# Splitting the first weight chunk into two halves, with one low half on GpSimd

**Trace summary.** The page is one execution under the profiler, slowest core; times in us unless marked ns, Lnnn a source line. Parts: engine busy times, 40 slices in busy tenths (PEclk is TensorE's granted clock), DMA queues, the critical chain, the costliest instruction groups (busy, mean ns, idle before and its releaser), DMA issues.

```text
span 764.5 us, 9665 instructions
## 1 busy us (share of the span) xinstructions
PE 714.8 (93%) x3423; PEld 599.2 (78%) x3423; DVE 531.8 (70%) x593; ACT 417.8 (55%) x454; POOL 93.9 (12%) x128
## 2 busy tenths in 40 slices
PE   3999999999999999999569999999999999978994
PEld 3888888888888888888458888888888888856783
DVE  4849486453365525844569999999999999966625
ACT  6482933452344342133237787777877778852713
POOL 2040411110011123000041100000000000004101
PEclk9999999999999999999669999999999999988998
DMA  8831314223122375243547999999999999787002
GB/s 241 272 112 56 111 56 143 92 97 110 56 82 97 125 270 169 96 181 141 190 133 307 379 408 408 415 408 418 418 416 414 417 410 415 319 307 266 5 1 110
DMA packets 57170, 173.33 MB, mean 227 GB/s; under 512 B 8080, under 2 KB 27056, under 8 KB 44720
## 3 DMA queue, kind: packets, MB, share of 16 engines
q1 hardware_dynamic: 47856, 146.67, 50.3%
q10 hardware_dynamic: 5824, 13.63, 4.8%
q0 software_dynamic: 3456, 12.58, 4.6%
HBM read 156.10 MB, written 16.78 MB: 226 GB/s over the span
## 4 chain that ended last, share of the span: by engine, by line
PE 82%; DVE 6%; DMA 4%; ACT 3%; issue 3%; POOL 1%; SPq 0%; POOLq 0%; DVEq 0%; ACTq 0%
PE bank L1629 25%; PE bank L1631 25%; PE bank L1630 25%; PE bank L1857 2%; DMA raw<-in_w_in_dram 1%; PE bank L1738 1%; PE bank L1891 1%; ACT whi L878 1%; PE bank L1726 1%; DVE wlo L1188 1%; DMA yg<-expert_out_scratch,slot_i 1%; PE bank L1782 1%; DMA h_scratch<-h 1%; PE bank L1728 1%; PE bank L1727 1%
## 5 line engine op out<-in xcount | busy, mean ns | idle before, releaser
L1188 DVE TENSOR_TENSOR wlo<-raw,whi 128x2048 fp32r<-128x2048 f32 x127 | 290.4, 2296 | 65.1 <-ACT whi L878 56.8
L878 ACT ACTIVATE whi<-raw 128x2048 fp32r<-128x2048 f32 x127 | 244.4, 1924 | 80.4 <-PE bank L1631 73.4
L1629 PE MATMUL bank<-hT_hi,whi 128*128 128x512 f32 x256 | 103.2, 403 | 4.1 <-DVE hT_lo L1212 4.1
L1629 PE MATMUL bank<-whi,XT_hi 128*128 128x512 f32 x256 | 103.9, 406 | 1.7 <-DVE XT_lo L1485 1.5
L1630 PE MATMUL bank<-hT_lo,whi 128*128 128x512 f32 x256 | 101.5, 396 | 0.0
L1631 PE MATMUL bank<-hT_hi,wlo 128*128 128x512 f32 x256 | 101.4, 396 | 0.0
L1631 PE MATMUL bank<-whi,XT_lo 128*128 128x512 f32 x256 | 101.0, 395 | 0.0
L1630 PE MATMUL bank<-wlo,XT_hi 128*128 128x512 f32 x256 | 100.9, 394 | 0.0
L1629 PEld LDWEIGHTS bank<-hT_hi,whi 128*128 128x128 f32 x256 | 49.3, 192 | 15.2 <-issue 4.5
L1629 PEld LDWEIGHTS bank<-whi,XT_hi 128*128 128x128 f32 x256 | 48.9, 191 | 11.5 <-DVE XT_lo L1485 1.9
L1631 PEld LDWEIGHTS bank<-hT_hi,wlo 128*128 128x128 f32 x256 | 49.1, 192 | 10.6
(11 more groups left out here) (261 smaller groups left out, 1245.0 us busy)
## 6 DMA issues: line engine op xcount, KB each, us to landing
raw<-in_w_exp_gate_dram SPq DMA_DIRECT2D x32, 1024.0 KB, 10.6
raw<-in_w_exp_up_dram SPq DMA_DIRECT2D x32, 1024.0 KB, 9.1
raw<-in_w_exp_down_dram SPq DMA_DIRECT2D x32, 1024.0 KB, 9.9
raw<-in_w_in_dram SPq DMA_DIRECT2D x18, 1024.0 KB, 5.3
expert_out_scratch<-Y SPq DMA_DIRECT2D x16, 512.0 KB, 5.9
gates_scratch<-stage ACTq DMA_DIRECT2D x16, 256.0 KB, 2.0
raw<-in_w_out_dram SPq DMA_DIRECT2D x4, 1024.0 KB, 5.1
raw<-in_w_ple_gate_dram SPq DMA_DIRECT2D x4, 1024.0 KB, 11.4
```

The costliest lines, as they stand in the source:

```text
L878: act.activation(whi[c % SPLIT_SLOTS][:], raw[raw_slot[c]][:], copy).then_inc(hi_ready, 1)
L1188: dve.tensor_tensor(wlo[c % SPLIT_SLOTS][:], raw[raw_slot[c]][:], whi[c % SPLIT_SLOTS][:].bitcast(F32), ALU.subtract).then_inc(lo_ready, 1)
L1629: pe.matmul(dst, lhs[0], rhs[0], start=first, stop=False)
```

**Old kernel.**

| | before |
|---|---|
| median of 3 runs | 767.25 us (766.26 to 768.66) |
| profiled execution, its own time | 766.23 us |
| its span | 764.5 us |
| PE (TensorE matmul) busy | 714.8 us, 93% of the span |
| DVE (VectorE) busy | 531.8 us, 70% |
| ACT (ScalarE) busy | 417.8 us, 55% |
| POOL (GpSimd) busy | 93.9 us, 12% |
| chain that ended last | PE 82%, DVE 6%, DMA 4%, ACT 3%, issue 3%, POOL 1% |

**Computes.**

```python
h = rms_norm(x, norm_mix[i])          # x: 1 x 512 x 1024, float32
proj = h @ w_in[i]                    # 1024 x 4608: q, k, v, xr, xg and two gates
q, k, v, xr, xg, gate_attn, gate_rnn = jnp.split(proj, SPLIT_POINTS, axis=-1)
...                                   # attention, RG-LRU, output projections
h = rms_norm(x, norm_moe[i])
x = x + hierarchical_moe(h, ...)      # 16 experts, top 2 of one group
gate = jax.nn.sigmoid(rms_norm(x, norm_ple[i]) @ w_ple_gate[i])
x = x + gate * (p[i] @ w_ple_proj[i])
return rms_norm(x, norm_final)
```

**Patch.** Chunk 0 is loaded by two transfers, of blocks 0 to 3 and 4 to 7. ScalarE makes the high part of each half when that half is in. VectorE makes only the low part of the first half; GpSimd makes that of the second, once both high halves are done. TensorE's first job starts with blocks 0 to 3 and waits for the second half ahead of block 4. Two small casts of VectorE (`before_b`, `ones_b`), which are used only in the routing, are moved from ahead of this work to behind the split of chunk 1, and TensorE's wait for them to where they are used. The load that takes chunk 0's buffer again also waits for GpSimd.

```diff
--- before.py
+++ after.py
@@ -487,6 +487,9 @@
         lo_ready = sem("lo_ready")
         w_used = sem("w_used")
         x_in = [sem(f"x_in{i}") for i in range(T)]
+        first_half_in = sem("first_chunk_half_in")
+        first_half_hi = sem("first_chunk_half_hi")
+        second_half_lo = sem("first_chunk_second_half_lo")
         params_in = sem("params_in")
         g_mix_in = sem("g_mix_in")
         g_ple_in = sem("g_ple_in")
@@ -669,6 +672,8 @@
                     sp.wait_ge(lo_ready, last + 1 + PER_IT * it)
                 elif c >= C_MORE:
                     sp.wait_ge(w_used, C_MOE)
+                if c == RAW_SLOTS:
+                    sp.wait_ge(second_half_lo, 1)
                 dst = raw[s][:].rearrange("p (k n) -> p k n", k=src.shape[1])
                 sp.dma_start(dst, src).then_inc(raw_in[s], 16)
 
@@ -686,7 +691,9 @@
                 load(c + 2, it, down[:, 0:2, :])
                 load(c + 3, it, down[:, 2:4, :])
 
-            load(0, 0, chunks[0])
+            first = raw[0][:].rearrange("p (k n) -> p k n", k=KD)
+            sp.dma_start(first[:, 0:4, :], chunks[0][:, 0:4, :]).then_inc(first_half_in, 16)
+            sp.dma_start(first[:, 4:8, :], chunks[0][:, 4:8, :]).then_inc(raw_in[0], 16)
 
             rows = [(conv_w[0].rearrange("j (m p) -> (j m) p", p=P), CW * RB)] + [
                 (t[0].rearrange("(m p) -> m p", p=P), RB) for t in (conv_b, b_rg_a, b_rg_x, rg_lambda)]
@@ -765,6 +772,9 @@
             pool.iota(token_id[:], pattern=[[P, T]], base=0, channel_multiplier=1).then_inc(consts_made, 1)
             for i in range(T):
                 root_of_ms(0, i)
+            pool.wait_ge(hi_ready, 1)
+            pool.tensor_tensor(wlo[0][:, CH // 2:], raw[0][:, CH // 2:], whi[0][:, CH // 2:].bitcast(F32),
+                               ALU.subtract).then_inc(second_half_lo, 1)
 
             for job in JOBS:
                 if job[0] == "rg":
@@ -887,7 +897,10 @@
             for i in range(T):
                 act.wait_ge(x_in[i], 16)
                 squares(0, i, x_sb[:, i, :], junk)
-            hi_part(0)
+            act.wait_ge(first_half_in, 16)
+            act.activation(whi[0][:, 0:CH // 2], raw[0][:, 0:CH // 2], copy).then_inc(first_half_hi, 1)
+            act.wait_ge(raw_in[0], 16)
+            act.activation(whi[0][:, CH // 2:], raw[0][:, CH // 2:], copy).then_inc(hi_ready, 1)
             act.wait_ge(g_mix_in, 16)
             for k in range(KD):
                 b = wait_full(act, ("hT", k))
@@ -1200,10 +1213,9 @@
                 dve.tensor_scalar(x_sb[:, i, :], x_sb[:, i, :], rstd[:, 0, i:i + 1], None, ALU.mult)\
                     .then_inc(xn_ready, 1)
 
-            dve.wait_ge(consts_made, 1)
-            dve.tensor_copy(before_b[:].bitcast(BF16), before[:]).then_inc(consts_cast, 1)
-            dve.tensor_copy(ones_b[:].bitcast(BF16), ones[:]).then_inc(consts_cast, 1)
-            lo_part(0)
+            dve.wait_ge(first_half_hi, 1)
+            dve.tensor_tensor(wlo[0][:, 0:CH // 2], raw[0][:, 0:CH // 2], whi[0][:, 0:CH // 2].bitcast(F32),
+                              ALU.subtract).then_inc(lo_ready, 1)
             for k in range(KD):
                 dve.wait_ge(hT_hi_ready, k + 1)
                 b = wait_full(dve, ("hT", k))
@@ -1214,6 +1226,9 @@
                     .then_inc(free_of(("hT", k)), 1)
 
             lo_part(1)
+            dve.wait_ge(consts_made, 1)
+            dve.tensor_copy(before_b[:].bitcast(BF16), before[:]).then_inc(consts_cast, 1)
+            dve.tensor_copy(ones_b[:].bitcast(BF16), ones[:]).then_inc(consts_cast, 1)
             b = wait_full(dve, "params")
             dve.tensor_copy(params[:], b[:, 0:(CW + 4) * RB]).then_inc(free_of("params"), 1)
             wait_read(dve, "params")
@@ -1650,7 +1665,6 @@
                     if i == T - 1:
                         ins.then_inc(full_of(("hT", k)), 1)
             hT = (hT_hi, hT_lo)
-            pe.wait_ge(consts_cast, 2)
             for job in JOBS:
                 kind = job[0]
                 if kind in ("xr", "xg", "q", "k", "g"):
@@ -1662,10 +1676,18 @@
                         c, j = chunk_of[kind, job[1]], job[2]
                     else:
                         c, j = chunk_of[kind, job[1] // 2], job[1] % 2
-                    w = chunk(c, KD)
+                    if job == JOBS[0]:
+                        pe.wait_ge(first_half_hi, 1)
+                        pe.wait_ge(lo_ready, 1)
+                        w = [t[0][:].rearrange("p (k n) -> p k n", k=KD) for t in (whi, wlo)]
+                    else:
+                        w = chunk(c, KD)
                     b = wait_free(pe, job)
                     for k in range(KD):
                         if job == JOBS[0]:
+                            if k == 4:
+                                pe.wait_ge(hi_ready, 1)
+                                pe.wait_ge(second_half_lo, 1)
                             wait_read(pe, ("hT", k))
                         ins = mm3(b[:], [t[:, k, P * j:P * j + P] for t in w], [t[:, k, :] for t in hT],
                                   k == 0, k == KD - 1)
@@ -1818,6 +1840,7 @@
             transpose_x2(1, T - 1)
             logits_of(T - 1, 1)
 
+            pe.wait_ge(consts_cast, 2)
             pe.wait_ge(both_ready, 1)
             b = wait_free(pe, "pos")
             for i in range(T + 1):
```

**Estimate beforehand.** The chain was taken as handed down from TensorE's late start, with VectorE gapless from params to xc_lo at 41.11 us. Of 2.3 us at the start, 2.1 to 2.2 reach the end: 765.1 us, range 763.9 to 766.7.

**Outcome.** The kernel needs nearly the same time, 0.41% less.

| | before | after |
|---|---|---|
| median of 22 runs each | 766.36 us (764.14 to 768.66) | 763.0 us (761.03 to 766.86) |
| ratio, with its 95% interval | | 0.9959 [0.9948, 0.997] |
| profiled execution, its own time and span | 766.23, 764.5 us | 761.03, 759.3 us |

The ratio makes the gain 0.0041 x 766.36 = 3.1 us, with an interval of 2.3 to 4.0 us.

A forecast was written before the change was run, and what follows sets the result against it.

The forecast's parts named there:

- Where the start goes: Start of kernel: high part done near 13.3 us, hT_lo from 14.0, TensorE's first product near 15.0 instead of 17.36, 2.3 us earlier.
- VectorE then bounds the stage, and none of that is kept: Behind TensorE's start: an earlier clock recovery would save over 1 us, but VectorE bounds the stage and nothing is kept.
- The low part of chunk 1 and the parameters: VectorE: chunk 1's low part near 22.2 us, two casts 0.4 us, params near 22.6 instead of 24.76.
- GpSimd off the path: Chunk 0's second low half: GpSimd takes 4.6 us, 13.3 to 17.9; TensorE's block 4 comes near 20, so no delay.
- GpSimd did not slow VectorE here: Opposite case, at hT_lo and second low half: GpSimd and VectorE slow each other on SBUF, front gives nothing, 767.8 us.

The follow-up runs named there:

- the one load: The changed kernel with chunk 0 loaded by one transfer, ScalarE still making two halves after it and GpSimd its low half: 764.61 us, ratio 0.9972 [0.9954, 0.999].

**Why the prediction came out too small.**

The prediction was 765.1 us, 2.2 us less than the 767.25 us it started from, with a range down to 763.9 us. Measured were 763.0 us, outside the range, and a gain of 3.1 us against runs of the kernel before alongside. Of the 2.1 us between 765.1 and 763.0, 0.9 us is chance in the starting point: the 767.25 us was the median of three runs, and 22 runs gave 766.36 us. The other 1.2 us is gain that was not forecast (by the medians 3.4 us instead of 2.2).

**The main cause.** TensorE's first product starts 2.4 to 2.9 us earlier (14.47 and 14.95 us in two traces, against 17.36 and 17.29), and it starts at the full clock, 2.4 GHz, where the job had begun at 1.2: a granted clock of 1.00 from 17.3 to 19.0 us, against 0.50. By the start of the attention scores, 3.2 to 3.8 us are gained (100.60 and 101.13 us, against 104.31 and 104.37), and the measured total of 3.1 us is no more and no less than that within its interval of 2.3 to 4.0 us. The clock's share is shown by one trace of the kernel before with TensorE's wait filled with repeated transposes: the product started at 16.94 us with a granted clock of 1.00, and the scores at 102.53 us, which is 1.8 us earlier, 0.4 of it by a transfer that landed sooner. Counted from TensorE's first product, the scores come after 87.0 and 87.1 us in the kernel before, after 85.6 us with the wait filled, and after 86.1 and 86.2 us in the changed kernel. So the clock alone is worth 1.4 to 1.5 us, of which the changed kernel keeps 0.8 to 0.9, on top of the 2.4 to 2.9 us of its earlier start.

**Where the start goes: right.** The prediction had ScalarE's high part of the chunk done near 13.3 us, VectorE's first low part of the activations (hT_lo, which releases TensorE) begun near 14.0 and the first product near 15.0. The second trace of the changed kernel has 13.33, 13.94 and 14.95. The first has all three about half a microsecond earlier, since the second half of the chunk was in at 11.79 us instead of 12.27. The landing of the chunk moves by this much from run to run: ScalarE began on the whole chunk at 12.20, 12.13 and 11.78 us in three traces with the old load. Two terms were a little short: half an activation took 1.06 us, not 0.96, and VectorE's low half 1.22 us, not 1.15. The sum had room for the first, as 12.20 + 0.96 is 13.16 and not 13.3.

**"VectorE then bounds the stage, and none of that is kept": wrong, and this is the step that failed.** The prediction saw that a shorter idle time might leave the clock up and save over 1 us, and then put that at nothing, since VectorE works without a gap from the copy of the parameters to the second low part of the convolution (xc_lo), which the products of the recurrent gates need. The runs show 0.8 to 0.9 us kept. Two things were overlooked. First, VectorE itself had waited 0.86 us for TensorE ahead of that copy, for the transpose of the parameters behind job 0; a faster TensorE takes that wait away. In the kernel before with the filled wait the copy came at 23.40 us instead of 24.76, of which the sooner transfer makes 0.4 and this wait the rest. In the changed kernel this wait is gone at either clock: from TensorE's first product to the copy it was 7.4 us at the old clock (24.76 - 17.36), and 15.0 + 7.4 is ahead of the 22.6 us forecast for the copy. So it is the second point that counts there. Second, ending at the same time is not the same as waiting. In the kernel before, the second xc_lo was done at 41.80 us (41.11 + 0.69), and TensorE took it up only at 42.52, after six products with the first xc_lo, which had been done since 37.79; these first gates start ScalarE's chain. There was 0.7 us of slack, and when the clock gave its 1.5 us, TensorE waited no more than 0.32 us in one trace and 0.21 in the other. From the start of the product ahead of this wait to that of the next it is 0.72 and 0.62 us, instead of 0.23, and this 0.4 to 0.5 us is most of what VectorE did take back. In the kernel before:

```profile
41.13 0.40 PE L1629 MATMUL bank<-xc_hi,wg_hi 128*128 128x512 f32 x1
...
42.52 0.40 PE L1629 MATMUL bank<-xc_hi,wg_hi 128*128 128x512 f32 x1
```

Those are the first product of the first gates and of the second. In the changed kernel, the waits of TensorE (us in total, times, longest):

```profile
PE bank L1644 <- DVE hT_lo L1224: 1.3, 1, 1.3
...
PE bank L1644 <- DVE xc_lo L1277: 0.5, 2, 0.3
```

The 0.5 us holds a second wait of 0.2 us at 74.8 us, which the kernel before has too, with 0.36 us.

**The low part of chunk 1 and the parameters: a little off.** The copy was expected near 22.6 us, 2.1 us earlier than 24.76. It came at 21.79 and 22.28 us, 3.0 and 2.5 us earlier. In the first of these traces ScalarE's high part of chunk 1 began at 17.31 us instead of 18.57, so 1.3 us sooner and not 0.8, as the chunk before it had landed sooner; in the second it began at 17.80 us, the 0.8 us of the prediction. The two casts took 0.27 us and not 0.4.

**GpSimd off the path: right.** Its low half took 2.37 us, half of the 4.6 us allowed for, and was done by 15.3 us (12.93 + 2.37). TensorE, at the full clock, came to block 4 at 17.29 us, four blocks of about 0.7 us after 14.47, not near 20. The 4.6 us was twice the 2.32 us of GpSimd's products of 512 columns, taken as the worst case; it is the mean of four, which the trace lists with 1.29 to 3.35 us. GpSimd did not slow VectorE here: the eight hT_lo steps took 5.36 us beside GpSimd and 5.35 us with VectorE alone. The Trainium skill, GPSIMD Engine Reference, section "Specifications", says that the two contend where a VectorE instruction has two inputs in SBUF. The trace agrees on both sides: hT_lo reads PSUM and, at full size, one input in SBUF and keeps its length, while in the kernel before a low part, with two inputs in SBUF, took 2.76 us at 49.89 us beside GpSimd's products of 128x512, against 2.29 us where GpSimd was idle.

**What stays open.** Whether GpSimd's half is worth anything: with VectorE making both halves the kernel took 764.52 us, ratio 0.9965 [0.9947, 0.9984], against 0.9961 [0.9943, 0.998] for the changed kernel in the same series, and one of its two traces reached the scores at 101.09 us, level with the changed kernel. In the other the clock fell to one half 0.5 us after the first product, and it reached them at 103.15. How often the clock falls after an idle time of 1.3 to 1.6 us is not known either: two traces of the changed kernel show none. The two casts were not moved alone. In the kernel before they took 0.3 us while VectorE waited for ScalarE anyway; in the changed kernel they stand in VectorE's way to the parameters, with 0.27 us, and no run shows what that costs or what it saves ahead of the first low half. Last, the traces show the gain up to the scores and not to the end: from there to the end the eight traces of all the kernels took 658.2 to 663.7 us, a spread wider than the gain, and in the second pair the changed kernel was 3.2 us ahead at the scores and 2.3 us behind at the end (766.64 against 764.38 us). That the gain reaches the end rests on the many runs, whose interval of 2.3 to 4.0 us has the 3.2 to 3.8 us inside it.

**What to carry to other kernels.**

Where TensorE waits at the start of a stage, price the shortened wait twice: once for the start, and once for the products behind it, which may run at 2.4 instead of 1.2 GHz. Before you write a gain off because another engine ends at the same time, look at when its result is taken up, and whether that engine had itself waited for the one that gets faster. A change at the very start of a kernel is also best compared over many runs or from a mark that both traces share, since the first transfers land at other times from run to run: the whole chunk was in at 11.78 to 12.20 us, and the second half of the split one at 11.79 to 12.82 us.

**What the runs showed of the hardware that was not expected.**

**A wait of TensorE costs more than its length, and not the same in every run.** After 4.1 and 4.6 us of idle time ahead of the first product of the weights the granted clock was 0.50 in both traces; after 1.3 and 1.6 us, and after 0.3 us with the wait filled, it was 1.00; after 2.2 to 2.6 us it fell to 0.50 in two traces (VectorE making both halves, and the one load) and stayed at 1.00 in one (VectorE making both halves). After the idle time of 1.75 to 1.9 us ahead of the scores it fell in six of the eight traces, 1.2 to 2.1 us behind the first product, and not in the other two; of the two traces of the changed kernel, with the same instructions, it fell in one and not in the other. The row of the changed kernel at 106.80 us is the one where it did not, and the row under it is that of the kernel before:

```profile
106.80:109.50 2.70, 2.70 (x14) 2.23 (x13) 2.70 (x4) 2.70 (x5) 2.00 (x4) 1.00 0.00 0
```

```profile
106.80:109.50 2.70, 2.70 (x8) 2.17 (x8) 2.46 (x8) 0.19 (x1) 0.00 (x0) 0.54 0.00 0
```

It is about 14 products against 8 in 2.7 us. From the first product of the scores to the next place where TensorE starts on scores, the changed kernel took 100.1 us where the clock stayed up and 103.2 us where it fell, and the kernel before 101.6 us in both its traces. The Trainium skill, TensorE: Matmul & The Clock Gate, Part 1, says that "the default state is throttled, and activity releases the throttle", and that the number of slow products varies between runs of one kernel. The traces agree: the same program showed both clocks at the same place. Part of the spread of the 22 runs of the changed kernel, 761.03 to 766.86 us, goes with it: the mean granted clock was 0.966 in the fastest and 0.959 in the slowest, though one run at 0.967 took 765.19 us. It is also why a single pair of profiles misleads: the first pair, 5.2 us apart, overstated the gain, and the second had the kernels in the other order.
